# MLP of a decoder step: eight block products against seven, with its intermediate passed through DRAM

**Profiler page.** How to read it: one execution, slowest core, us unless ns; L and a number is a source line. 1 busy time by engine, 2 the same in 40 slices (tenths; PEclk the granted TensorE clock), 3 DMA queues, 4 the chain that set the end, 5 groups by cost and what they waited for, 6 DMA issues and landing times.

```text
span 3251.5 us, 63720 instructions
## 1 busy us (share of the span) xinstructions
PE 3143.5 (97%) x29084; PEld 3077.6 (95%) x29084; DVE 1111.6 (34%) x1397; ACT 811.9 (25%) x1003; POOL 1248.5 (38%) x516
## 2 busy tenths in 40 slices
PE   8999999999888799999899999999999999999997
PEld 8999989999877799888799999999999999999997
DVE  6417964444765523112323212111111212111123
ACT  5432121223111223111223212122222212222221
POOL 6864433333200244322244444444444444444442
PEclk9999999999999899999999999999999999999998
DMA  7663423222300234465422222222222222222222
GB/s 270 216 185 93 104 85 127 90 88 91 106 16 3 94 119 136 157 214 194 178 96 92 92 92 92 91 93 95 92 92 91 91 93 96 93 92 91 91 92 78
DMA packets 146637, 357.60 MB, mean 110 GB/s; under 512 B 22976, under 2 KB 73408, under 8 KB 143680
## 3 DMA queue, kind: packets, MB, share of 16 engines
q1 hardware_dynamic: 111920, 317.53, 29.8%
q10 hardware_dynamic: 34448, 35.99, 3.5%
HBM read 332.34 MB, written 21.13 MB: 109 GB/s over the span
## 4 chain that ended last, share of the span: by engine, by line
PE 90%; DVE 7%; issue 1%; DMA 1%; ACT 1%; ACTq 0%; DVEq 0%
PE gp L1556 81%; DVE work L340 2%; PE gp L941 1%; PE mp L1318 1%; PE mp L1335 1%; PE mp L941 1%; PE gp L1605 1%; DVE work L1172 1%; PE mp L1347 0%; PE mp L1366 0%; DVE work L1219 0%; DVE work L2028 0%; PE mp L1616 0%; DVE work L394 0%; PE mp L526 0%
## 5 line engine op out<-in xcount | busy, mean ns | idle before, releaser
L1536 POOL TENSOR_TENSOR lo<-raw,hi 128x1024 fp32r<-128x1024 f32 x512 | 1248.3, 2442 | 1960.4 <-ACT hi L1688 1939.9
L1556 PE MATMUL gp<-xh,hi 128*128 128x260 f32 x5120 | 1457.4, 285 | 13.2 <-DVE xl L1883 12.1
L1556 PE MATMUL gp<-xh,lo 128*128 128x260 f32 x5120 | 1449.3, 283 | 0.0
L1556 PE MATMUL gp<-xl,hi 128*128 128x260 f32 x5120 | 1445.1, 282 | 0.0
L1688 ACT ACTIVATE hi<-raw 128x1024 fp32r<-128x1024 f32 x516 | 545.9, 1060 | 2060.2 <-PE gp L1556 1993.9
L1556 PEld LDWEIGHTS gp<-xh,hi 128*128 128x128 f32 x5120 | 966.5, 189 | 25.4 <-issue 20.2
L1556 PEld LDWEIGHTS gp<-xl,hi 128*128 128x128 f32 x5120 | 965.7, 189 | 0.7
L1556 PEld LDWEIGHTS gp<-xh,lo 128*128 128x128 f32 x5120 | 966.0, 189 | 0.0
L1556 PE MATMUL gp<-uh,lo 128*128 128x260 f32 x2048 | 578.7, 283 | 0.0
L1556 PE MATMUL gp<-uh,hi 128*128 128x260 f32 x2048 | 578.5, 282 | 0.0
L1556 PE MATMUL gp<-ul,hi 128*128 128x260 f32 x2048 | 576.5, 281 | 0.0
(11 more groups left out here) (332 smaller groups left out, 2069.8 us busy)
## 6 DMA issues: line engine op xcount, KB each, us to landing
raw<-in_w_up SPq DMA_DIRECT2D x128, 512.0 KB, 3.2
raw<-in_w_down SPq DMA_DIRECT2D x128, 512.0 KB, 3.3
raw<-in_w_in SPq DMA_DIRECT2D x100, 512.0 KB, 3.3
raw<-in_w_k SPq DMA_DIRECT2D x32, 512.0 KB, 4.4
raw<-in_w_v SPq DMA_DIRECT2D x32, 512.0 KB, 4.3
raw<-in_w_out SPq DMA_DIRECT2D x32, 512.0 KB, 3.3
raw<-in_w_q SPq DMA_DIRECT2D x32, 512.0 KB, 5.0
work<-in_cache_k SPq DMA_DIRECT2D x32, 512.0 KB, 5.9
```

The costliest lines, as they stand in the source:

```text
L1536: nc.gpsimd.tensor_tensor(lo[:, s, :], raw[:, s, :], hi[:, s, :].bitcast(F32), ALU.subtract).then_inc(lo_ready, 1)
L1556: last = nc.tensor.matmul(gp[:, par, h, 0:c1 - c0], w, m[:, c0:c1], start=a, stop=b)
```

**Old kernel.**

| what | value |
|---|---|
| three runs, us | 3251.61, 3254.8, 3255.1 (median 3254.8) |
| profiled execution | span 3251.5 us from first to last instruction; no time of its own is listed beside it |
| TensorE busy | 3143.5 us |
| VectorE, ScalarE, GpSimd busy | 1111.6, 811.9, 1248.5 us |
| moved by DMA | 357.60 MB, mean 110 GB/s |

**Reference program.**

```
hm = rmsnorm(x, g_mlp)
x  = x + square(relu(hm @ w_up)) @ w_down      # 2048 -> 8192 -> 2048
y  = rmsnorm(x, g_final)
```

**Change tried.** The MLP is done in two phases over 64 groups. A group takes four weight slabs (a 2 x 2 square A11, A21, A22, A12) and makes seven products of 24 matmuls (a Strassen-Winograd scheme), from sums of slabs and sums of token/channel quarters. First 32 groups of w_up (up), then 32 of w_down (down).

- GpSimd's subtractions end with O; it later fills D with zeros four times.
- VectorE makes, per group, four slab sums (m_sum) and seven lo parts (m_low) of 128 x 1024. It combines the products: in up groups u_two (two ops of 260), c_22 (260), c_cross (520), then u_sums (520, 260, 260) on relu-squared quarters and u_low (1820); in down groups c_mid, d_mid, c_fin, a_fin, d_fin (520 each) and d_u2 (520 and 1560) update D. Sums of intermediate quarters are made once, so seven kinds of them are kept.
- ScalarE makes seven hi parts per group (m_hi), copies one product out of PSUM (first_copy, in up groups also last_copy), does relu, square (1040 each) and u_hi (1820), and issues the DMAs: u_store writes the seven kinds, hi and lo, 0.93 MB each, to u_scratch in DRAM per up group; u_load reads them per block f, seven loads of 1.06 MB, once per four down groups.
- The raw, sums and lo slots become five (raw4, sums4 and lo4 lie over constants that are no longer needed), hi stays at four. The list of waits per product (seven_up, seven_down) holds a bank until it was read.
- The row norm is not applied to the up product: relu-squared of the unnormed value is multiplied at the end, in finish_quads, by 1/(mean + eps) (rs2, a quarter of its reciprocal in each of groups 1 to 4). X goes to DRAM after O and comes back in the last block.
- Before the first group, VectorE makes t_new, t_three, t_two and t_four (2080 columns) from the quarters of x * g_mlp, and each of the seven operands gets x_hi and x_low (2080).
- finish_quads and add_squares (for the final norm) stand at the ends of groups 61, 62 and 63 and after the last.

The parts of the diff that order the work (lines that only name memory, and helpers of the same pattern as those shown, are left out; c_mid, d_mid, c_fin, a_fin and d_fin are one 520-column update of D each, after products 1, 3, 4, 5 and 6):

```diff
+            for g in range(GROUPS):
+                for a in (A11, A21, A22, A12):
...
+                    elif r == RING:
+                        sp.wait_ge(unit_done, U_O + 4)
+                    elif a == A11:
+                        sp.wait_ge(S("m_lo"), SEVEN * (g - 2) + 6)
+                    elif a == A12:
+                        sp.wait_ge(S("m_lo"), SEVEN * (g - 1) + 7)
+                    else:
+                        sp.wait_ge(S("m_sum"), 4 * (g - 1) + 3)
...
-            for i in range(1, UNITS // RING):
+            for i in range(1, U_MLP // RING):
                 for s in range(RING):
                     pool.wait_ge(hi_ready, i * RING + (s + 1))
                     nc.gpsimd.tensor_tensor(lo[:, s, :], raw[:, s, :], hi[:, s, :].bitcast(F32), ALU.subtract).then_inc(lo_ready, 1)
+            for dq in range(DQ):
+                pool.wait_ge(S("u_stored0"), 32 * (UPG // 2))
+                if dq:
+                    pool.wait_ge(S("u_stored1"), 32 * (UPG // 2))
+                if dq == DQ - 1:
+                    pool.wait_ge(S("r_moved"), 16)
...
+            def chain(g, i, bank, k0, nk, xhi, xlo, start):
+                n = SEVEN * g + i
...
+                    wl = lo_of(n)[:, (k0 + k) * P:(k0 + k + 1) * P]
+                    for w, m, a, b in ((wh, xhi, k == 0 and start, False), (wh, xlo, False, False), (wl, xhi, False, k == nk - 1)):
+                        last = nc.tensor.matmul(bank, w, m[:, k, :], start=a, stop=b, skip_group_check=not start)
...
+                z = g % 2
+                for i, bank in enumerate((pa(z), pc_(z), pb(z), pd(z), pc_(z), pa(z), pd(z))):
+                    pe.wait_ge(S("m_lo"), SEVEN * g + i + 1)
+                    if g == 0:
...
+                    if i == 2 and g >= 2:
+                        pe.wait_ge(m_evac, ev(g - 2, "u2"))
+                    if i == 4:
+                        pe.wait_ge(m_evac, ev(g, "w"))
+                    if i == 5:
+                        pe.wait_ge(S("m_t"), g + 1)
+                    if i == 6:
...
+            def m_hi(n):
+                g, i = n // SEVEN, n % SEVEN
+                if n >= SEVEN * GROUPS:
+                    return
+                if i in RAW_OF:
+                    landed(act, g, RAW_OF[i])
+                else:
+                    act.wait_ge(S("m_sum"), 4 * g + i)
...
+            def relu_square(g):
+                z = g % 2
+                act.wait_ge(m_evac, ev(g, "cross"))
+                act.wait_ge(S("m_a"), g + 1)
+                nc.scalar.activation(F[:, z, 0:4, :], F[:, z, 0:4, :], ACT.Relu).then_inc(S("m_sq"), 1)
+                act.wait_ge(S("m_sq"), 2 * g + 1)
+                nc.scalar.activation(F[:, z, 0:4, :], F[:, z, 0:4, :], ACT.Square).then_inc(S("m_sq"), 1)
...
+            def u_store(g):
+                f, j, z = g // QT, g % QT, g % 2
+                act.wait_ge(S("m_uhi"), g + 1)
+                act.dma_start(ud[f, :, :, 0, j, :], uh[:, z, :, :].bitcast(F32)).then_inc(S(f"u_stored{z}"), 16)
+                act.wait_ge(S("m_usum"), 4 * g + 4)
+                act.dma_start(ud[f, :, :, 1, j, :], ul[:, z, 1:8, :].bitcast(F32)).then_inc(S(f"u_stored{z}"), 16)
...
+            def u_load(f, i):
+                act.dma_start(ub[:, f % 2, UPOS[i], :, :, :].bitcast(F32), ud[f, :, KIND[i], :, :, :]).then_inc(u_landed[f % 2] if f else u_first[i // 2], 16)
...
+            for g in range(1, GROUPS):
+                n = SEVEN * g
...
+                        for z in range(2):
+                            act.wait_ge(S(f"u_stored{z}"), 32 * (UPG // 2))
...
+                        act.wait_ge(S(f"x_spilled{c}"), 32)
+                        act.dma_start(X_f[:, 4 * c:4 * c + 4, :], xt[:, 4 * c:4 * c + 4, :]).then_inc(S(f"x_loaded{c}"), 16)
+                m_hi(n + 3)
...
+                first_copy(g)
+                if g == UPG - 1:
...
+                    for i in range(4, 6):
+                        u_load(0, i)
+                m_hi(n + 7)
...
+                if g <= UPG:
+                    u_store(g - 1)
+                if g == 6:
+                    act.wait_ge(S("m_inv"), 4)
+                    act.dma_start(rt, rs2).then_inc(S("r_moved"), 16)
...
+                m_hi(n + 9)
+                if g > GROUPS - DQ:
...
+            act.wait_ge(S("m_final"), 2 * DQ - 1)
+            nc.scalar.activation(sq_f, X_f[:, 4 * DQ - 4:4 * DQ, :], ACT.Square).then_inc(S("sq"), 1)
+            act.wait_ge(S("ss"), 5)
+            for h, (c0, c1) in enumerate(two):
+                nc.scalar.activation(rstd_f[:, c0:c1], mp[:, h, 0:H2], ACT.Sqrt, scale=1.0 / DM, bias=epst[:, 0:1]).then_inc(S("root"), 1)
             for c in range(4):
                 act.wait_ge(S("y_final"), 4 * c + 4)
-                act.dma_start(O["y_t"][:, 4 * c:4 * c + 4, :], X[:, 4 * c:4 * c + 4, :]).then_inc(S("y_stored"), 16)
...
+            def m_sum(g, i):
...
+                low_slot_free(dve, n)
+                if i == 1:
+                    landed(dve, g, A21)
+                    landed(dve, g, A22)
+                    a, b, op = raw_of(4 * g + A21), raw_of(4 * g + A22), ALU.add
...
+                    a, b, op = raw_of(4 * g + A21), raw_of(4 * g + A11), ALU.subtract
+                if i == 4:
+                    landed(dve, g, A12)
+                    dve.wait_ge(S("m_sum"), 4 * g + 2)
+                    a, b, op = sums_of(n - 2), raw_of(4 * g + A12), ALU.subtract
+                V.tensor_tensor(sums_of(n), a, b, op).then_inc(S("m_sum"), 1)
...
+            def m_low(n):
+                if n >= SEVEN * GROUPS:
+                    return
+                if n % SEVEN in RAW_OF:
+                    low_slot_free(dve, n)
+                dve.wait_ge(hi_ready, U_MLP + n + 1)
+                V.tensor_tensor(lo_of(n), source(n), hi_of(n).bitcast(F32), ALU.subtract).then_inc(S("m_lo"), 1)
...
+            def u_two(g):
+                z = g % 2
+                dve.wait_ge(unit_done, U_MLP + SEVEN * g + 3)
+                dve.wait_ge(S("m_t"), g + 1)
+                V.tensor_tensor(u2[:, 0, :], pb(z), u2[:, 0, :], ALU.add).then_inc(m_evac, 1)
+                dve.wait_ge(m_evac, ev(g, "u2"))
+                V.tensor_tensor(w_c, u2[:, 0, :], pc_(z), ALU.subtract).then_inc(m_evac, 1)
...
+            def c_cross(g):
+                z = g % 2
+                dve.wait_ge(unit_done, U_MLP + SEVEN * g + 7)
+                V.tensor_tensor(F[:, z, 0:2, :], u2[:, 0:1, :].broadcast_to([P, 2, H2]), mp[:, 2 * z:2 * z + 2, 0:H2],
...
+            def u_sums(g):
+                z = g % 2
+                dve.wait_ge(S("m_sq"), 2 * g + 2)
+                V.tensor_tensor(F[:, z, 4:6, :], F[:, z, 2:4, :], F[:, z, 0:1, :].broadcast_to([P, 2, H2]), ALU.subtract).then_inc(S("m_usum"), 1)
+                dve.wait_ge(S("m_usum"), 4 * g + 1)
+                V.tensor_tensor(F[:, z, 6, :], F[:, z, 4, :], F[:, z, 3, :], ALU.add).then_inc(S("m_usum"), 1)
+                dve.wait_ge(S("m_usum"), 4 * g + 2)
...
+                dve.wait_ge(m_evac, ev(g, "u2"))
+                dve.wait_ge(m_evac, ev(g, "w"))
+                if g >= UPG + DQ:
+                    dve.wait_ge(m_evac, ev(g - DQ, "d_fin"))
+                three = D[:, (g - UPG) % DQ, :, :, :, :].rearrange("p q m t n -> p q (m t) n")[:, :, 1:4, :]
+                V.tensor_tensor(three, three, u2.unsqueeze(2).broadcast_to([P, 2, 3, H2]), ALU.add).then_inc(m_evac, 1)
...
+                x4 = X_f[:, 4 * dq:4 * dq + 4, :]
+                if dq == 0:
...
+                lane.done(V.tensor_tensor(d4, d4, rs2_f.unsqueeze(1).broadcast_to([P, 4, T]), ALU.mult))
+                dve.wait_ge(S(f"x_loaded{dq}"), 48)
+                V.tensor_tensor(x4, x4, d4, ALU.add).then_inc(S("m_final"), 1)
...
+            m_sum(0, 1)
+            m_low(0)
+            dve.wait_ge(S("gs"), UK)
+            dve.wait_ge(unit_done, U_O + 31)
+            V.tensor_tensor(t_new, g_half[0][0], g_half[0][1], ALU.subtract).then_inc(S("xt"), 1)
+            x_low(0)
+            m_sum(0, 2)
+            x_low(1)
+            m_low(1)
+            add_residual(KT - 1)
+            dve.wait_ge(S("gs"), KT)
+            V.tensor_tensor(t_three, g_half[1][1], g_half[0][1], ALU.subtract).then_inc(S("xt"), 1)
+            dve.wait_ge(S("xt"), 2)
+            V.tensor_tensor(t_two, t_three, g_half[0][0], ALU.add).then_inc(S("xt"), 1)
+            dve.wait_ge(S("xt"), 3)
+            V.tensor_tensor(t_four, t_two, g_half[1][0], ALU.subtract).then_inc(S("xt"), 1)
+            m_sum(0, 3)
+            m_sum(0, 4)
+            m_low(2)
+            x_low(2)
+            accumulate("m", KT - 1, T)
+            m_low(3)
+            x_low(3)
+            m_low(4)
...
+            for g in range(1, UPG):
+                n = SEVEN * g
+                m_sum(g, 4)
+                c_cross(g - 1)
+                m_low(n + 2)
+                m_low(n + 3)
+                m_low(n + 4)
+                u_sums(g - 1)
+                if 1 <= g <= 4:
```

(80 more changed lines are left out.)

437 lines of the change are left out of this document (349 added, 88 removed).

**Effect.** The kernel now needs 3.3% less time.

Four runs of the changed kernel took 3142.24 to 3148.46 us, median 3147.3; four runs of the kernel before beside them 3251.61 to 3256.56, median 3255.0. The ratio is 0.9668, 95% interval 0.9655 to 0.9682: 108 us less. Forecast were 3135 and a range of 3110 to 3190. The profiled execution took 3146.49 us, its span 3144.5.

The account below looks back on a forecast made before the run. TensorE's matmuls bound the MLP, plus a closing tail. 1758.1 + 19.5 + 1285.8 + 9 + 2.5 + 2 + 17 = 3093.9, with the tail 3131.8 span, or 3135 by the median; range 3110 to 3190.

Parts of the forecast that it names:

- T0: End of the last O tile, where the MLP starts; put at 1758.1 us.
- the reciprocals: Groups 1 to 4 each carry a quarter of one reciprocal on VectorE, already behind: 3.4 us.
- the turn: From up to down, group 32 carries u_sums and u_low besides down updates: 2.5 us lost; GpSimd's zero fills 0.
- the last groups: finish_quads and add_squares hold VectorE at the ends of groups 61 and 62: TensorE pauses 13 us, lower clock adds 4.
- tail: After TensorE's end, the late d_fin, closing norm, scalings and store take 37.9 us instead of 23.0.
- The walk of one up group: VectorE and ScalarE ops of one up group, overlapping, close at 20.06 us, level with TensorE's 20.09.
- the rival at 3167: VectorE paces the up phase, without overlap or with more ScalarE waits: 21.2 us per group, total 3167; 20%.
- My 0.3 us per up group: Up groups take 20.4 us, with 0.3 for semaphore gaps: 31 x 0.3 = 9 us.
- the start: Start of the MLP: VectorE's operand sums and low parts delay the first products; 16 us lost, 19.5 with the reciprocal.
- the bursts: ScalarE issues seven loads before hi 3, delaying VectorE's low 3: 2 us over all seven bursts (0 to 12).
- The rival of late tiles: Weight tiles arrive late beside stores and load bursts: about 3336 if 3.3 us late per group, 3190 at 1 us; 8%.
- the rival with pauses in every group: Pauses long enough to lower the clock in every group, 2.5 us lost 64 times: +160, 3295; 3%.

Follow-up runs that it names:

- the combined version: Against the changed kernel: intermediate loads issued by GpSimd, squares added a group later, block 0's last three loads held until group 30's stores landed; 3127.3 us, 0.9609 to 0.9641.

**Why the prediction came out right.**

The forecast was a sum, and here are its steps against the trace of the changed kernel (us). Group 1 begins with the matmul at 1788.11, group 31 with the one at 2399.57; TensorE ends at 3105.2, and "third d_u2" is that at 2487.64.

```profile
1788.11 0.40 PE L1810 MATMUL gp<-xs,hi 128*128 128x260 f32 x2
...
2399.57 0.40 PE L1810 MATMUL gp<-xs,hi 128*128 128x260 f32 x2
```

| step | forecast | measured | difference |
|---|---|---|---|
| T0 | 1758.1 | 1752.2 | -5.9 |
| T0 to group 1's first product | 36.2 | 35.9 | -0.3 |
| 30 up groups, with the reciprocals | 615.1 | 611.5 | -3.6 |
| group 31 and the turn, to the third d_u2 | 71.7 | 88.1 | +16.4 |
| 27 down groups | 544.4 | 548.9 | +4.5 |
| the last groups, to TensorE's end | 68.7 | 68.6 | -0.1 |
| tail | 37.9 | 39.3 | +1.4 |
| span | 3132 | 3144.5 | +12.4 |

**Where the time came from.** From T0 to the end the kernel before took 1493.4 us, the changed one 1392.3: 101.1 saved, where 119.7 was forecast, out of 184.6 us of matmuls taken away. The other 5.9 us lie ahead of T0, where nothing was changed and the variants scatter by 16 us; they are no merit of the change, and of the forecast neither. In the stage itself the forecast was 18.6 us too low, and by luck a third of that was made up there.

**The mis-sized term: the turn.** "Group 32 carries u_sums and u_low besides the down updates ...: 2.5 us" and "I take 0, their queue being empty" for the zero fills. The turn lost 18.6 us (86.7 against 68.1 at the measured pace of matmuls). I had sized the loads by the issue instructions' own 0.32 to 0.70 us and the fills by GpSimd's speed. What counts is what lies ahead of each: the issue stood 6.24 and 8.17 us with a run of megabyte transfers out, and with it ScalarE's hi copies; and the fills waited for stores that took 20 us. Moving the loads to another queue gave back 5 to 6 us in the turn (86.7 and 87.7 in two profiles of the changed kernel, 82.0 then), and the combined version, where three of them are also held back, 5.7 more (82.0 to 76.3). About 8 are left. There VectorE waits 5.6 us for a fill and TensorE 5.0 us, in the end for a load that was held back; a version without the fills, or with the loads let go earlier, wasn't tried. In the changed kernel the fills cost TensorE less than VectorE's waits suggest: its longest pauses are 3.11 us, for a low part behind the 8.17 us issue, 2.83 for d_mid, 1.78 for c_mid behind a fill and 1.72 for the copy behind the 6.24 us issue. And the forecast had no slow clock in the turn, where it cost some 5 us. That the order of loads and stores alone is not the cause, the variant with the loads behind the stores shows.

**The overlap on VectorE.** The walk of one up group closed at 20.06 us by a spacing of 1.14 us for 1024 columns. Measured: ops of 1217 to 1220 ns, groups of 20.24 us. The rule of the Trainium skill (VectorE: DVE Perf Modes, "The DRAIN you can't avoid"), by which the next op waits for an empty pipe, would have given 21.2: the rival at 3167 fell. The section itself adds, which the prediction left out, that an op that is not held starts earlier, and the trace agrees: the low part of 1.22 us at 2414.09 is followed by a sum at 2415.22, 0.09 us before it ends. That one more op adds its whole 1.24 us confirms that the walk had nothing to spare; VectorE's own loop is then about 20.2 to 20.3 us (21.47 less 1.24 or 1.14), 0.2 above the walk, and in the up groups the trace cannot tell it from TensorE's pace.

**The pace.** My 0.3 us per up group (9 in all) was put down to gaps on VectorE. TensorE is busy 606 of 608 us there, and 20.24/168 is 0.1205 us a matmul, not 0.1196: the size was half (0.15 us), the reason wrong. The other 4.3 us of these 30 groups are the lag of the start and the reciprocals (3.4 forecast), and they lie in the first group or two (21.41 us from the first crossed op to the second, then 20.23, so the reciprocals of groups 2 to 4 cost nothing that shows). In the down phase, where I had counted none, 27 x 168 x 0.0007 = 3 of the 4.5 us are this. Why the spacing is 0.6 to 0.8% longer than before stays open; no two starts of matmuls are over 0.13 us apart between 1900 and 2380 us, so it is not a wait at the borders of the products. The other part are the bursts, 3.5 us in all (548.9 against 545.4 with loads on another queue and spread) where 2 was forecast.

**Transfers.** The rival of late tiles (3190 to 3336) did not come: 12.0 us of VectorE's waits in the down phase, nearly all made good within a group. The version with one more op per down group shows that it was near: with that op in VectorE's leeway, each burst costs 4 to 6 us more.

**The start and the last groups.** Both were walked op by op and came out within a microsecond. The start did so in its parts: the first product waits 4.2 us (4.1 forecast), and the operands' low parts end within 0.4 us of the walk. In the last groups two errors cancel: TensorE pauses 5.53 and 6.21 us (5.7 and 7.4 forecast), and the lower clock costs about a microsecond more than the 4 us forecast. The tail's 1.4 us are mostly the column sum, four matmuls that take 2.10 us after a pause of 17.35 at clock 0.53, where 1.16 was taken from rows in which TensorE had been busy. The clock stood at 1.00 inside both loops and at 0.87 and 0.94 around the pauses; the rival with pauses in every group fell.
